# Column groups for five own-row projections, and a different division of the weight buffers

**Profile.** The page is one execution under the profiler, slowest core; times in us unless marked ns, Lnnn a source line. Parts: engine busy times, 40 slices in busy tenths (PEclk is TensorE's granted clock), DMA queues, the critical chain, the costliest instruction groups (busy, mean ns, idle before and its releaser), DMA issues.

```text
span 550.1 us, 11004 instructions; the slowest of 8 cores (539.2 to 550.1 us)
## 1 busy us (share of the span) xinstructions
PE 487.3 (89%) x4693; PEld 304.8 (55%) x4693; DVE 312.7 (57%) x425; ACT 221.6 (40%) x324; POOL 68.9 (13%) x142
## 2 busy tenths in 40 slices
PE   0636999999979997999979999989989779999994
PEld 0413777777757654555544555556555446666662
DVE  0013766556763556432652356124769979999883
ACT  5742466444431211031000301020477567878761
POOL 8400000500022100320033002300020000000000
PEclk9966899999996998999979999999989879999998
DMA  7997585788850597669536785675488999999980
GB/s 216 273 291 241 174 253 161 233 245 270 280 200 1 156 365 248 210 176 321 158 89 200 225 264 165 176 248 169 136 271 270 343 320 318 321 323 338 323 287 24
DMA packets 44550, 127.63 MB, mean 232 GB/s; under 512 B 4936, under 2 KB 15761, under 8 KB 44502
## 3 DMA queue, kind: packets, MB, share of 16 engines
q1 hardware_dynamic: 40484, 121.07, 69.1%
q0 software_dynamic: 2144, 4.53, 3.1%
q10 hardware_dynamic: 1874, 1.33, 1.0%
HBM read 125.97 MB, written 0.94 MB: 231 GB/s over the span
## 4 chain that ended last, share of the span: by engine, by line
PE 60%; DVE 7%; issue 1%; ACT 1%; DVEq 0%; ACTq 0%
PE gp L675 33%; PE dp L675 8%; PE dp L852 4%; DVE w_lo L1359 3%; PE dp L861 3%; PE gp L693 2%; PE dp L911 2%; PE dp L898 1%; PE dp L863 1%; PE dp L886 1%; PE dp L832 1%; PE dp L889 1%; PE dp L875 1%; DVE x_own L1708 1%; DVE tmp L1707 0%
## 5 line engine op out<-in xcount | busy, mean ns | idle before, releaser
L1359 DVE TENSOR_TENSOR w_lo<-raw,w_hi 128x1024 fp32r<-128x1024 f32 x104 | 123.5, 1221 | 34.0 <-ACT w_hi L1106 32.8
L675 PE MATMUL gp<-raw,own_h 128*77 128x512 f32 x224 | 112.7, 627 | 3.4 <-DVE mod_sum L1470 3.4
L1106 ACT ACTIVATE w_hi<-raw 128x1024 fp32r<-128x1024 f32 x104 | 106.5, 1055 | 17.6 <-PE gp L675 10.9
L1520 DVE TENSOR_TENSOR mm<-mm,dp 128x256 f32<-128x256 f32 x36 | 13.7, 419 | 78.0 <-PE dp L863 78.0
L675 PE MATMUL gp<-hn_hi,w_hi 128*128 128x512 f32 x128 | 54.8, 428 | 2.5 <-DVE hn_lo L1386 2.5
L675 PE MATMUL gp<-hn_lo,w_hi 128*128 128x512 f32 x128 | 52.5, 410 | 0.0
L675 PE MATMUL gp<-hn_hi,w_lo 128*128 128x512 f32 x128 | 52.4, 409 | 0.0
L675 PEld LDWEIGHTS gp<-raw,own_h 128*77 128x77 f32 x224 | 29.5, 150 | 40.0 <-issue 34.1
L1192 ACT ACTIVATE p<-dp 128x256 f32<-128x256 f32 x20 | 7.8, 389 | 95.2 <-PE dp L852 95.2
L1409 DVE SCALAR_TENSOR_TENSOR acc<-xp,vecs,acc 128x512 f32<-128x512 f32 x48 | 37.9, 789 | 1.7
L615 POOL TENSOR_TENSOR nb<-at,lvl 128x512 f32<-128x512 f32 x20 | 25.9, 1299 | 73.9 <-DVE at L1505 43.5
(11 more groups left out here) (291 smaller groups left out, 746.7 us busy)
## 6 DMA issues: line engine op xcount, KB each, us to landing
raw<-in_w_in SPq DMA_DIRECT2D x72, 512.0 KB, 5.7
raw<-in_w_ff SPq DMA_DIRECT2D x64, 512.0 KB, 13.0
raw<-in_ada_w SPq DMA_DIRECT2D x32, 512.0 KB, 9.2
ada<-in_ada_w SPq DMA_DIRECT2D x16, 512.0 KB, 15.4
raw<-in_final_ada_w SPq DMA_DIRECT2D x16, 512.0 KB, 4.8
raw<-in_w_a_out SPq DMA_DIRECT2D x8, 512.0 KB, 7.0
raw<-in_w_b_out SPq DMA_DIRECT2D x8, 512.0 KB, 4.4
raw<-in_w_o SPq DMA_DIRECT2D x8, 512.0 KB, 8.6
```

Source lines behind the costliest of these rows:

```text
L675: last = T_.matmul(out, lhs, rhs, start=start and n == 0, stop=stop and n == len(pairs) - 1)
L1106: AC(hi_at[part_place[f]], raw_at[raw_place[i]], ACT.Copy).then_inc(S["hi_done"], 1)
L1359: TT(lo_at[p], raw_at[raw_place[SPLIT[f]]], hi_at[p].bitcast(F32), ALU.subtract).then_inc(S["lo_done"], 1)
L1520: last = TT(m, m, cols(dp[:, 2 + t, 0:n * HP * CH], l, t), ALU.add)
```

**Old kernel.**

- time, median of 3 (lowest to highest): 549.39 us (548.94 to 550.29)
- the profiled execution's own time: 551.79 us
- its span, slowest core (core 4): 550.1 us
- spans of all cores: 539.2 to 550.1 us
- mean granted TensorE clock: core 4, all cores: 0.938, 0.938 to 0.958
- busy: TensorE, VectorE, ScalarE: 89%, 57%, 40%
- DMA: bytes, mean rate: 127.63 MB, 232 GB/s

**Computes.**

```python
proj = hn @ w_in
pb, pc, ph, q, k, v, z, a, bb, ga, gb = jnp.split(proj, split_at, axis=-1)
ya, conv_a_new = causal_dwconv(pc * ph, conv_a_past, conv_a_w)
ya = (pb * ya) @ w_a_out
...                                    # conv and SiLU of q, k, v; gated delta rule in chunks of 64 tokens
o = rmsnorm(o, out_norm_g) * jax.nn.silu(z.reshape(b_, t, N_HEADS, HEAD_V).astype(jnp.float32))
yb = o.reshape(b_, t, VAL_DIM).astype(hn.dtype) @ w_b_out
y = (jax.nn.sigmoid(ga) * ya + jax.nn.sigmoid(gb) * yb) @ w_o
...
x = x + gt1 * y
hn = rmsnorm(x, norm2_g[l]) * (1 + sc2) + sh2
x = x + gt2 * (jnp.square(jax.nn.relu(hn @ w_ff1[l])) @ w_ff2[l])
```

**Change tried.** Two things are changed.

1. The blocks Q, PC, PH, PB and Z are computed in another layout. A weight piece is taken in four column groups of 256 columns, each going to its own 32 output partitions, and the 77 rows in three spans of 32 rows, beginning at rows 0, 32 and 45 (rows 45 to 63 are computed twice). The result stands as 128 partitions x 768. The copies out of PSUM and the product of PC and PH work on that form, and the transposes that follow take six 128x128 tiles in place of eight of 77x128. GA and GB stay as they were.
2. From the Q block on there are 18 raw places in place of 13: 8 in the region of `hn` and 4 in two of the three first split pairs, beside the 6 old ones. Five pairs of split parts are used behind the keys and values in place of seven, and two pieces are split ahead of the recurrence's end, not three.

```diff
-MORE_RAW, MORE_PARTS = 7, 4
+MORE_RAW, MORE_PARTS = 12, 4
+TAIL_PARTS = (0, 3, 4, 5, 6)
+EARLY_PARTS = 2
...
     raw_at = [raw[:, i, :] for i in range(RAW)] + \
-        [sb(f"raw_{i}", [P, D], at=r_hn + i * D * 4)[:, :] for i in range(MORE_RAW)]
+        [sb(f"raw_{i}", [P, D], at=at)[:, :] for i, at in enumerate(
+            [r_hn + i * D * 4 for i in range(KT)] + [r_ring + (RAW + i) * D * 4 for i in (1, 2, 4, 5)])]
...
-    raw_place, raw_before = ring_places(N_PIECES, RAW0, RAW, MORE_RAW)
-    part_place, part_before = ring_places(N_SPLIT, PART0, PARTS, MORE_PARTS)
...
+    raw_place = ring_places(N_PIECES, RAW0, RAW, MORE_RAW)
+    part_place = [f % PARTS if f < N_KV else TAIL_PARTS[(f - N_KV) % len(TAIL_PARTS)] for f in range(N_SPLIT)]
+    raw_before, part_before = earlier_use(raw_place), earlier_use(part_place)
...
-        return [N_KV + k + PARTS - KT for u, k in mix_at(g, step) if u == "GB" and k + PARTS >= KT]
+        return [N_KV + k + EARLY_PARTS - KT for u, k in mix_at(g, step) if u == "GB" and k + EARLY_PARTS >= KT]
...
+    SPANS = (0, 32, R - 32)
+    NSLOT = len(SPANS) * QT
+
+    def slots(u):
+
+        return pair(u).rearrange("p b c -> p (b c)")[:, 0:NSLOT]
...
+        def slots_step(u, b, k):
+
+            w = piece(pos(b, k))[0].rearrange("p (h q c) -> p h q c", h=2, q=4)
+            out = slots(u).rearrange("p (s h c) -> p s h c", h=2, c=P)
+            for n, first in enumerate(SPANS):
+                for q in range(4):
+                    last = T_.matmul(out[32 * q:32 * q + 32, n], own_h[:, k, first:first + 32], w[:, :, q, :],
+                                     start=k == 0 and n != 1, stop=k == KT - 1, skip_group_check=True)
+            last.then_inc(S["w_used"], 1)
+
+        def turn_slots(src, out):
+
+            for n, first in enumerate(SPANS):
+                for h in range(2):
+                    last = T_.transpose(turned(out)[:, h, :, first:first + 32],
+                                        src[:, n * QT + h * P:n * QT + h * P + P], ident[:, :])
+            return last
...
-                rows_step(pair(u), MIX_BLOCK[u], k, [own_h[:, k, :]], k == 0, k == KT - 1)
+                if u in SLOT_UNITS:
+                    slots_step(u, MIX_BLOCK[u], k)
+                else:
+                    rows_step(pair(u), MIX_BLOCK[u], k, [own_h[:, k, :]], k == 0, k == KT - 1)
...
-                turn(src, pair(u)).then_inc(S["turned"], 1)
+                turn_slots(src, pair(u)).then_inc(S["turned"], 1)
...
-                AC(out[0:R, :], row_pair(u), func, scale=scale).then_inc(free(u), 1)
+                if u in SLOT_UNITS:
+                    AC(out[:, 0:NSLOT], slots(u), func, scale=scale).then_inc(free(u), 1)
+                else:
+                    AC(out[0:R, :], row_pair(u), func, scale=scale).then_inc(free(u), 1)
...
-                TT(pch[0:R, :], row_pair(u), pch[0:R, :], ALU.mult).then_inc(free(u), 1)
+                TT(pch[:, 0:NSLOT], slots(u), pch[:, 0:NSLOT], ALU.mult).then_inc(free(u), 1)
...
-        done = [N_KV + PARTS]
+        done = [N_KV + EARLY_PARTS]
```

More of the change, by code:

```diff
@@ L260, in build @@
     raw_full = [nc.alloc_semaphore(f"raw_full{i}") for i in range(RAW + MORE_RAW)]
-    ada0_full = [nc.alloc_semaphore(f"ada0_full{i}") for i in range(KT)]
+    ada0_full = raw_full[RAW:RAW + KT]
     A = t_in
@@ L287, in build @@
     B_FF1, B_FF2 = (B_F10, B_F11, B_F12, B_F13), (B_F20, B_F21, B_F22, B_F23)
+    SLOT_UNITS = ("Q", "PC", "PH", "PB", "Z")
     MIX_BLOCK = {"Q": B_Q, "PC": B_PC, "PH": B_PH, "PB": B_PB, "Z": B_Z, "GA": B_GA, "GB": B_GB}
@@ L334, in part, with earlier_use @@
         return SPLIT.index(i)
-    RAW0, PART0 = pos(B_Q, 0) + RAW, N_KV + PARTS
+    RAW0 = pos(B_Q, 0) + RAW
     def ring_places(n, first, old, more):
         order = [old + i for i in range(more)] + [(first + i) % old for i in range(old)]
-        place = [i % old if i < first else order[(i - first) % len(order)] for i in range(n)]
+        return [i % old if i < first else order[(i - first) % len(order)] for i in range(n)]
+    def earlier_use(place):
         before, last = [], {}
@@ L347, in ring_places @@
             last[p] = i
-        return place, before
-    raw_place, raw_before = ring_places(N_PIECES, RAW0, RAW, MORE_RAW)
-    part_place, part_before = ring_places(N_SPLIT, PART0, PARTS, MORE_PARTS)
-    raw_fills = [16 * raw_place[:i + 1].count(raw_place[i]) for i in range(N_PIECES)]
+        return before
+    raw_place = ring_places(N_PIECES, RAW0, RAW, MORE_RAW)
+    part_place = [f % PARTS if f < N_KV else TAIL_PARTS[(f - N_KV) % len(TAIL_PARTS)] for f in range(N_SPLIT)]
+    raw_before, part_before = earlier_use(raw_place), earlier_use(part_place)
+    raw_fills = [16 * raw_place[:i + 1].count(p) + (32 if RAW <= p < RAW + KT else 0) for i, p in enumerate(raw_place)]
     def lo_made(eng, f):
@@ L1102, in split @@
                 used(act, SPLIT[part_before[f]])
-            elif f >= PART0:
+            elif part_place[f] > PARTS:
                 act.wait_ge(S["s_done"], NCH + 1)
```

**Estimate beforehand.** TensorE was taken to bound the recurrence. From 549.4 us, 17 came off for the shorter pieces and 4 were added for fewer pairs and early splits, about 536.5 us, with a range of 528 to 544.

**After the run.** The edit cost 2.5% of the run time.

The changed kernel takes 564.62 us (median of 4) against 549.84 us for the kernel before beside it: a ratio of 1.0252, 95% interval 1.0215 to 1.0288. By the medians it is 14.8 us slower, where 13 us less had been forecast. One of the four executions of each kernel was some per cent slower than the rest (572.44 us before; 577.79 us after, with one die at a clock of 0.855 to 0.896), and the ratio is taken over the others.

A forecast was written before the change was run, and what follows sets the result against it.

The forecast's parts named there:

- A piece in column groups takes 1.43 us: Own-row projections in the recurrence: three passes of 0.475 us per piece, saving 18 to 23 us over 40 pieces.
- The shorter piece still hides the other engines: Recurrence: VectorE's `vn` is done 0.81 us after a piece begins, so 1.43 us cover it; 3 us allowed for waits and transposes.
- That leaves a gain of 15 to 20 us on the path: Recurrence: the 18 to 23 us saved by shorter pieces, less 3 us for waits at slower hand-overs and larger transposes.
- Five pairs cost 4 us in the tail: Behind the recurrence: only two pairs left while WB and WO pieces are held, and one split less ahead; 4 us added.
- One early split less: Behind the recurrence: one split less made ahead of its end was to cost 1.1 us, from 6.81 us for six.
- the two hand-overs at WB and WO: Behind the recurrence: VectorE in the middle of splits when the merge's or residual's first half could begin, some 1.5 us each.
- Five more raw places find little to shorten: Behind the recurrence: first blocks follow VectorE's splitting, later ones TensorE's products, so more raw places gain little; no separate size.
- The strongest way to the other side: Tail waits for `w_lo` at eleven blocks, some 1.5 us each, and recurrence gaps eating shorter pieces: about 553 us; slower 0.05.

**Why the prediction was wrong.**

The forecast was 536.5 us, 528 to 544; the kernel took 564.62 us. The main cause: the column groups put 48 instructions of TensorE into each of 40 pieces in place of 8, its code then came too late (11.3 us of waits in place of 0.3), and behind the waits its clock fell, so that the gain of 17.5 us was lost; and the five pairs made the end of the kernel 7.4 us longer, where 4 us had been allowed. Below, "the stretch" runs from the first Q piece to the last GB piece, "the tail" from there to the end, and a piece is one 128x1024 weight piece of an own-row projection. Point by point:

**A piece in column groups takes 1.43 us: right.** Over all cores the median from a piece's start to the next instruction is 1.433 us at full clock, and 1.87 us in the old layout. For 40 pieces that is 17.5 us.

**The shorter piece still hides the other engines: right.** Waits of TensorE in the stretch other than those at block boundaries are 9.2 us before and 8.9 us after.

**"That leaves a gain of 15 to 20 us on the path": this step failed.** It took for granted that TensorE has its instructions when it wants them, and put the 40 more instructions a piece at nothing. The gain was lost to waits for code, and to the lower clock behind them. Where the time went in the stretch (from the first Q piece to the last GB piece), mean us of the eight cores, from the trace's records:

| | before | changed | layout alone | rings alone | changed, light loads | rings alone, light loads |
|---|---|---|---|---|---|---|
| the 40 pieces | 76.5 | 66.0 | 63.4 | 77.4 | 59.8 | 76.7 |
| GA and GB pieces | 29.4 | 29.1 | 29.1 | 29.1 | 29.0 | 29.2 |
| steps of the recurrence and the rest | 96.3 | 101.9 | 101.2 | 96.8 | 98.0 | 96.3 |
| waits at block boundaries | 0.3 | 11.3 | 9.3 | 2.0 | 3.6 | 0.2 |
| other waits | 9.2 | 8.9 | 9.0 | 9.3 | 8.9 | 9.4 |
| the stretch | 212.3 | 217.7 | 212.5 | 215.1 | 199.9 | 212.3 |
| of it at 1.2 GHz | 12.4 | 28.2 | 20.5 | 14.1 | 9.4 | 12.4 |

(A block is 256 instructions of TensorE's code, shown below. "Layout alone" has the column groups with the old 13 raw places and seven pairs; "rings alone" has 18 raw places, five pairs and two early splits with the old form of the pieces. "Light loads" load 256 of 1024 columns of most of the own-row weight pieces; TensorE's instructions are the same. The rows miss up to 0.6 us of the stretch, the end of the last product.) The changed kernel has 11.0 us more of waits for code than before. And it has 15.8 us more at half the clock, in which TensorE does half the work: about 8 us, an estimate. They are seen in the pieces, which gained 10.5 us and not 17.5, and in the steps, which took 5.6 us more (1.7 of it under light loads too, where the larger transposes are). So of the gain of 17.5 us the waits for code took 11.0, the slower pieces 7.0 and the slower steps 5.6, and the stretch is 5.4 us longer (of the 12.6 us in pieces and steps the clock explains some 8 and the steps under light loads 1.7; the last 3 were not taken apart).

That the waits are for code is read in three ways. First, their place. TensorE's code arrives in packets of 16 KB, 256 instructions. Numbered by the trace's count of TensorE's instructions, divided by 256, the waits of core 7 that the profile calls "issue" stand at 11.73, 16.73, 17.73, 20.73, 27.73 and 29.73: always at the same place in a block, in a chain of products or in the middle of a piece alike. Second, the packet (times from the start of the execution): in the wait at 231.58 us (1.70 us long) it ended at 231.8, in that at 238.32 (2.27 us) at 239.2, in that at 257.20 (1.97 us) at 257.7. The timeline around the second (core 7):

```profile
237.80 0.24 PE L877 MATMUL dp<-p,mm 64*64 64x32 f32 x1
237.80 0.24 PE L879 MATMUL dp<-mm,p 64*64 64x32 f32 x1
240.58 0.24 PE L879 MATMUL dp<-mm,p 64*64 64x32 f32 x1 [2.27 <-issue]
```

TensorE stops inside a run of products of one kind, and nothing that it waits for is seen in the profile. In all 57 such waits over 0.3 us on the eight cores it goes on 1.2 to 1.6 us after the packet of the block it is about to enter has ended (median 1.40), wherever the wait began; in 25 of them the packet had ended before the wait began, so a block that is in by less than that is late too. Third, the experiment: with the loads made lighter and every instruction of TensorE kept, the waits fell from 11.3 to 3.6 us, the lower clock from 28.2 to 9.4 us and the stretch from 217.7 to 199.9 us, while the same loads in the old layout took only 2.8 us off. So with the code in time the layout is worth 12.4 us (212.3 to 199.9).

The cause has two parts. The code is used up faster: a block lasted 7.6 us in the median before (10% under 6.1 us), 6.2 us after (10% under 4.5 us). And it comes late: from the crossing of a block's boundary to the arrival of the next block 3.5 us in the median, 10% over 7.2 us. By the DMA rate it is a median of 1.3 us below 150 GB/s, 6.3 us at 250 to 320 GB/s, and about 5 us above that. Before, the median was 2.9 us, with 5.2 us as the upper tenth, under the 6.1 us. Either half alone brings only part of the waits: with the 40 pieces of the old layout cut into 12 narrow products each, the same number of instructions spread over 1.93 us a piece, they were 3.0 us, and with the quick pieces and light loads 3.6 us. The ring of raw places matters less: with the layout alone changed they were still 9.3 us.

The Trainium skill says, in "Runtime: NRT & Kernel Launch", section "Instruction fetch mechanics", that an engine's sequencer fetches its code by its own DMA queue in blocks of 256 instructions while it runs the block before, and that the cost of a boundary is mostly hidden. The blocks agree with this trace (43 packets and 0.70 MB, so 16 KB each); that the fetch is hidden holds for the kernel before (0.3 us) and not for the changed one (11.3 us), and there the measurement decides.

The clock is TensorE's granted clock. It fell behind waits, not in the pieces as such: the wait of 1.97 us at 257.2 us was followed by 10.2 us at 1.2 GHz, in which a piece took 2.79 us; under light loads, with the same pieces, only 9.4 us of the stretch were at 1.2 GHz, less than the 12.4 before. The Trainium skill's "TensorE: Matmul & The Clock Gate", part 1, has a gate that follows how busy the array has been, and the trace agrees with that.

**Five pairs cost 4 us in the tail: right in kind, too small.** It was foreseen that with three pieces of WB and of WO held for both halves only two pairs are left, and that VectorE would be in the middle of a split when the first half of a result could be taken up. The tail took 157.5 us in place of 150.0. By block (medians of the cores): WA 15.0 to 17.8 us, WB 14.7 to 15.4, WO with its residual 16.6 to 20.2; the feed-forward blocks, which had been thought free, about 0.2 us in sum (1.0 less at the start, 1.2 more at the hand-overs). VectorE at the first half of the residual, changed kernel, core 7:

```profile
442.88 1.23 DVE L1399 TENSOR_TENSOR w_lo<-raw,w_hi 128x1024 fp32r<-128x1024 f32 x1 [1.15 <-ACT w_hi L1143]
445.13 1.22 DVE L1399 TENSOR_TENSOR w_lo<-raw,w_hi 128x1024 fp32r<-128x1024 f32 x1 [1.02 <-ACT w_hi L1143]
...
452.05 1.23 DVE L1399 TENSOR_TENSOR w_lo<-raw,w_hi 128x1024 fp32r<-128x1024 f32 x1 [1.56 <-ACT w_hi L1143]
453.19 0.68 DVE L1747 TENSOR_TENSOR tmp<-gp,gt1b 77x512 f32<-77x512 f32 x1
```

Before (core 4), seven splits ran there without a gap and VectorE stood idle 1.18 us before `tmp`, waiting for TensorE:

```profile
432.60 8.15 DVE L1359 TENSOR_TENSOR w_lo<-raw,w_hi 128x1024 fp32r<-128x1024 f32 x7 [0.46 <-ACT w_hi L1106]
441.93 0.69 DVE L1707 TENSOR_TENSOR tmp<-gp,gt1b 77x512 f32<-77x512 f32 x1 [1.18 <-PE gp L675]
```

Now each split waits for a pair to come free (through ScalarE's `w_hi`), and the last of them pushes `tmp` back. On core 7 the residual began 14.1 us after WO's first product in place of 10.7. One early split less had been sized at 1.1 us, and each of the two hand-overs at WB and WO at 1.5; WA took 2.8 us more, WB 0.7 and WO 3.6. With the pairs and early splits alone changed the kernel took 7.2 us more than the kernel before (563.77 against 556.53 us), and its tail was 156.6 to 159.2 us on the four cores that kept their clock, so the 18 raw places are not needed for the longer tail. The two early splits were not tested apart from the pairs; the part of the lower clock in the tail was not either.

**Five more raw places find little to shorten: right.** In the stretch the rings cost a little instead: with the rings alone changed it was 2.8 us longer, 1.7 us of it waits at block boundaries; with the pairs and early splits alone it was 0.9 us longer (213.1 us).

**The main cause of the outcome, in sum.** Five pairs in place of seven, with one early split less, lengthen the tail by 7.4 us (with the rings alone changed the kernel took 558.46 us, ratio 1.0133), and the layout's 17.5 us are eaten by 11 us of waits for code and 12.6 us of slower pieces and steps, some 8 of it the lower clock (with the layout alone changed it took 550.68 us, ratio 0.9996). The two ratios make 1.0129; the whole change has 1.0252. Of this rest, some 6.7 us, the traces show 2.4 us in the mean of the cores: the stretch is 5.4 us longer, against 2.8 with the rings and 0.2 with the layout alone. The metric is the slowest of eight cores, and on each the waits fall differently: in the changed kernel core 7 had 37.5 us at the lower clock in the stretch and a stretch of 222.0 us, core 5 23.9 and 215.9. How much of the rest is that, stays open.

The strongest way to the other side had been put as gaps in the recurrence that eat the shorter pieces, and waits in the tail at each block, 553 us. The direction was this one; the gaps, though, were not of the other engines' making, and the tail lost its time at three places and not at eleven.

**What to carry to other kernels.**

Before cutting a product into smaller ones, count TensorE's instructions per microsecond beside the columns: an fp32 product is four of them here, and a block of 256 must last longer than the next one takes to come (here under 7.2 us in nine of ten cases, with a median of 6.3 us while weights load at 250 to 320 GB/s). An "issue" wait in the middle of a run of equal products, always at the same place modulo 256, was late code here, and it was paid a second time in the clock behind it. And when buffers move from one ring to another, look for the places where several are held at once (here three of five), since there the smaller ring is really two deep.

**What the runs showed of the hardware that had not been expected.**

- A block of TensorE's code is fetched only about when the block before it is begun: its packet came 0 to 11 us after that boundary, and TensorE went on into the new block 1.2 us or more after the packet had ended: 1.2 to 1.6 us in each of the 57 waits. That shows one block fetched ahead, no more.
- The fetch shares the DMA engines with the weights: the median from a boundary to the next block's arrival is 1.3 us below 150 GB/s and 6.3 us at 250 to 320 GB/s, taken over the 4 us ahead of the arrival, in the changed kernel, and 2.0 and 4.6 us in the kernel before. With light loads the median over all blocks fell from 3.5 to 2.1 us.
- A wait of 2 us can cost more than itself: behind the 1.97 us at 257.2 us came 10.2 us at 1.2 GHz.
